# Two weight halves side by side in two buffers, or element by element in one

**Trace summary.** The page is one execution under the profiler, slowest core; times in us unless marked ns, Lnnn a source line. Parts: engine busy times, 40 slices in busy tenths (PEclk is TensorE's granted clock), DMA queues, the critical chain, the costliest instruction groups (busy, mean ns, idle before and its releaser), DMA issues.

```text
span 1544.1 us, 32221 instructions
## 1 busy us (share of the span) xinstructions
PE 1514.0 (98%) x12450; PEld 1508.2 (98%) x12450; DVE 893.1 (58%) x1056; ACT 693.0 (45%) x761; POOL 76.3 (5%) x144
## 2 busy tenths in 40 slices
PE   8999999999989999999999999999999999999997
PEld 8999999999988999999999999999999999999996
DVE  8646555756656544675665565663444656556554
ACT  7444444434444344444454444443333444444452
POOL 2000001001230000110000000000000000000000
PEclk9999999999999999999999999999999999999999
DMA  8867576556887665545577776775556565566552
GB/s 278 276 182 247 179 224 189 153 161 198 253 243 207 200 197 170 167 153 200 181 243 250 232 225 219 251 237 169 182 179 179 175 188 180 173 183 195 181 178 97
DMA packets 145108, 307.78 MB, mean 199 GB/s; under 512 B 10112, under 2 KB 10240, under 8 KB 144528
## 3 DMA queue, kind: packets, MB, share of 16 engines
q1 hardware_dynamic: 139120, 268.73, 56.6%
q0 software_dynamic: 5920, 38.12, 7.6%
HBM read 301.39 MB, written 26.38 MB: 212 GB/s over the span
## 4 chain that ended last, share of the span: by engine, by line
PE 95%; DVE 2%; DMA 1%; issue 1%; ACT 1%; SPq 0%; DVEq 0%; ACTq 0%
PE acc L917 31%; PE acc L918 31%; PE acc L919 31%; DMA raw<-w_in 1%; DVE w_lo L553 1%; PE side L1010 1%; PE side L989 1%; ACT w_hi L355 0%; DVE yg L894 0%; PE side L1001 0%; PE side L1057 0%; DVE gate_a L730 0%; DVE tf L803 0%; PE side L976 0%; DVE tf L807 0%
## 5 line engine op out<-in xcount | busy, mean ns | idle before, releaser
L553 DVE TENSOR_TENSOR w_lo<-raw,w_hi 128x1024 fp32r<-128x1024 f32 x503 | 616.8, 1235 | 535.2 <-ACT w_hi L355 532.8
L355 ACT ACTIVATE w_hi<-raw 128x1024 fp32r<-128x1024 f32 x503 | 529.5, 1058 | 728.9 <-PE acc L919 664.2
L917 PE MATMUL acc<-h_hi,w_hi 128*128 128x264 f32 x2872 | 823.6, 287 | 5.9 <-DVE gate_a L730 3.8
L918 PE MATMUL acc<-h_lo,w_hi 128*128 128x264 f32 x2872 | 818.2, 285 | 2.1 <-issue 2.1
L919 PE MATMUL acc<-h_hi,w_lo 128*128 128x264 f32 x2872 | 817.7, 285 | 0.0
L917 PEld LDWEIGHTS acc<-h_hi,w_hi 128*128 128x128 f32 x2872 | 541.3, 188 | 8.2 <-DVE gate_a L730 4.8
L918 PEld LDWEIGHTS acc<-h_lo,w_hi 128*128 128x128 f32 x2872 | 541.4, 189 | 2.4 <-issue 2.3
L919 PEld LDWEIGHTS acc<-h_hi,w_lo 128*128 128x128 f32 x2872 | 541.5, 189 | 0.0
L917 PE MATMUL acc<-f_hi,w_hi 128*128 128x264 f32 x704 | 201.3, 286 | 3.5 <-issue 3.5
L918 PE MATMUL acc<-f_lo,w_hi 128*128 128x264 f32 x704 | 200.8, 285 | 0.0
L919 PE MATMUL acc<-f_hi,w_lo 128*128 128x264 f32 x704 | 200.7, 285 | 0.0
(11 more groups left out here) (186 smaller groups left out, 841.1 us busy)
## 6 DMA issues: line engine op xcount, KB each, us to landing
raw<-w_in SPq DMA_DIRECT2D x183, 512.0 KB, 4.1
raw<-w_ffn_in SPq DMA_DIRECT2D x176, 512.0 KB, 4.2
raw<-w_ffn_down SPq DMA_DIRECT2D x88, 512.0 KB, 4.5
raw<-w_out SPq DMA_DIRECT2D x32, 512.0 KB, 4.6
s_kv<-cache POOLq DMA_DIRECT2D x16, 1020.0 KB, 8.8
raw<-w_conv_out SPq DMA_DIRECT2D x16, 512.0 KB, 4.7
raw<-w_attn_out SPq DMA_DIRECT2D x8, 512.0 KB, 3.8
s_kv<-cache POOLq DMA_DIRECT2D x8, 508.0 KB, 5.0
```

Of the source, the lines that this page charges most:

```text
L355: act.activation(w_hi[:, s % RING], raw[:, s % RING], ACT.Copy).then_inc(hi_ready, 1)
L553: dve.tensor_tensor(w_lo[:, s % RING], raw[:, s % RING], w_hi[:, s % RING].bitcast(F32), ALU.subtract).then_inc(lo_ready, 1)
L917: pe.matmul(out, w_hi[:, slot, k, cols], backwards(m_hi[:, kt + k, :]), start=first and k == 0, stop=False)
L918: pe.matmul(out, w_hi[:, slot, k, cols], backwards(m_lo[:, kt + k, :]), start=False, stop=False)
```

**Old kernel.**

| | us |
|---|---|
| median of 3 runs | 1541.17 (1539.62 to 1542.8) |
| profiled execution | 1545.92 |
| its span, first to last instruction | 1544.1 |
| TensorE matmul busy | 1514.0 (98%) |
| TensorE weight load busy | 1508.2 (98%) |
| VectorE busy | 893.1 (58%) |
| ScalarE busy | 693.0 (45%) |
| granted TensorE clock, share of full speed | 0.993 |

**Reference program.**

```python
h = rmsnorm(x, norm_mix)
parts = jnp.split(h @ w_in, IN_SPLITS, axis=-1)            # 2048 -> 11776
branch_a = (b_gate * conv_y) @ w_conv_out                  # 1024 -> 2048
branch_b = att.reshape(n, t, ATT_W) @ w_attn_out           #  512 -> 2048
x = x + (sigmoid(gate_a) * branch_a + sigmoid(gate_b) * branch_b) @ w_out
h = rmsnorm(x, norm_ffn)
up, gate = jnp.split(h @ w_ffn_in, 2, axis=-1)             # 2048 -> 2 x 5632
x = x + (silu(conv(gate) + ffn_conv_b) * up) @ w_ffn_down  # 5632 -> 2048
```

**Change tried.** The two buffers become one, `w_split`, with a last axis of two: element n of `w_hi` and element n of `w_lo` are neighbours. `w_hi` and `w_lo` are now views of it in which consecutive elements are 8 bytes apart where they were 4 bytes apart. The buffer takes as many bytes as the two before, so nothing behind it moves, and no instruction is added or removed.

```diff
         raw = place("raw", [P, RING, 2, GW])
-        w_hi = place("w_hi", [P, RING, 2, GW], F32R)
-        w_lo = place("w_lo", [P, RING, 2, GW], F32R)
+        w_split = place("w_split", [P, RING, 2, GW, 2], F32R)
+        w_hi, w_lo = w_split[:, :, :, :, 0], w_split[:, :, :, :, 1]
         h_at = cursor[0]
```

**Estimate beforehand.** The prediction took TensorE to bound the kernel. It summed 0 on TensorE and 0 to 3 us at the starts against 1541 us, giving likeliest 1541.5 us, range 1536 to 1565 us.

**After the run.** The edit hardly moved the run time (-0.22%).

The changed kernel takes 1538.9 us (median of 18 runs, 1534.18 to 1541.36) against 1542.36 us (18 runs, 1538.83 to 1545.38). The ratio is 0.9978, with a 95% interval of 0.9968 to 0.9989: faster by 3.4 us, between 1.7 and 4.9.

What follows compares the result with a forecast made beforehand.

Steps and rivals of the forecast that it cites:

- the pace of 121 ns to stay: TensorE's projection matmuls: each with its weight load keeps costing 121 ns at a step of two.
- 0 on TensorE: Term of the sum for TensorE's matmul stream: the change adds no time there, against 1541 us.
- the bytes that the weight load sweeps: TensorE's weight load: at a step of two it sweeps about the bytes the moving operand sweeps already, taken as bearable.
- a slower ScalarE and VectorE stay hidden: Weight splits: a tenth more each makes 0.23 us per chunk, hidden by the ring; only starts feel 0 to 3 us.
- The rival named: Weight load 10% longer sets TensorE's pace: 12 ns on each of some 12,000 projection matmuls, near 1690 us; no separate chance.

**Why the prediction was wrong.**

The prediction was no measurable change, 1541.5 us, with a chance of 0.08 for faster by over 0.2%; the kernel became 0.22% faster (ratio 0.9978, 0.9968 to 0.9989, so the 0.2% itself lies within the interval). The 1538.9 us lie inside the range of 1536 to 1565, but the direction was missed.

**The step that failed: "the pace of 121 ns to stay", and with it "0 on TensorE".** The pace was taken from one distance of 24 matmuls and treated as a property of the matmul, and the step was weighed by the bytes that the weight load sweeps, not by where its reads lie. The pace is a mean over four times that differ by up to 63 ns: chunks of 24 matmuls took 2.902, 2.953, 2.890 and 2.908 us in turn before, 2.933, 2.890, 2.893 and 2.903 us after. The mean per matmul fell from 121.4 to 121.0 ns; 33 ns less per four chunks makes 4.2 us over 503 chunks, against 3.4 us measured (1.7 to 4.9). That the forecast of 0 came this near is luck: the first of the four times rose by 31 ns and the second fell by 63, and nothing in the prediction says that the four would nearly cancel.

**The main cause is on TensorE: how the weight read and the activation read that run at the same time lie to each other in memory.** Four results show it. With one buffer in which the two halves alternate in blocks of 128 columns, so that the slots lie as in the changed kernel but the step is one, the four times of before came back to the nanosecond. With the split instructions of ScalarE and VectorE cut to one column per row, the four times of before and of after stayed as they were, so no meeting with these instructions makes them. In the kernel before every weight tile starts at the same place modulo 256 bytes, so its four times come with the place of the activations. With each weight row padded by 32 bytes, so that the weights move on modulo 256 as the activations do, the pattern of four went and nearly all running chunks took the same time, and this time hung on the place of the weights: 2.935 us with buffers starting 128 or 192 bytes later, 2.902 us with 64. That last kernel was forecast at a ratio of 0.9965 to the kernel before and came out at 0.9962 (0.9948 to 0.9976).

The Trainium skill ("TensorE: Matmul & The Clock Gate", Step-by-step: what each phase is for) speaks of two independent SBUF read ports, one for the streaming operand and one for the weights. The runs differ in so far as the timing is not independent: among the kernels with padded weight rows, a start of 64 instead of 128 bytes for the weight buffers alone took a chunk from 2.935 to 2.902 us, and the measurement decides.

What stays open: why a step of two yields just these four times. The runs show that the relation of the addresses matters, not which part of the memory two reads meet in. A forecast from single chunks of the kernel before, 2.89 and 2.95 us for the padded kernels with starts of 128 and 192, was wrong (2.935 in both).

**The step that held: a slower ScalarE and VectorE stay hidden.** The prediction allowed each a tenth more per chunk and put the cost at a few us at most. It is this extra tenth that stays hidden, and not the splits as a whole: with both cut to one column per row the kernel before took 1525.0 us in a single run, against 1543.8. ScalarE's copy went from 1058 to 1190 ns, 12%, VectorE's subtraction from 1235 to 1237. TensorE's matmuls sat idle for 1.5 us until VectorE's split before and for 1.6 after, so nothing came through. With the halves in blocks, at a step of one, ScalarE was back at 1057 ns, so the step is what costs there. The Trainium skill ("SBUF — State Buffer", Door 1: The DMA port swizzle) says that two accesses to a line of 16 bytes are enough for full bandwidth, which a step of two fp32 elements still gives; VectorE agrees, ScalarE's write does not. The write alone is only part of it: the first half copy of the first chunk (512 elements), which runs before VectorE and TensorE touch the weights, went from 630 to 658 ns, 4%. Where the rest of the 12% comes from stays open.

**The rival named: a weight load that takes 10% longer and sets the pace, 1690 us.** In the profile the load did get longer, 189 to 195 ns, and the pace became shorter all the same. The duration of an overlapped weight load was the wrong quantity; the distance of starts was the right one.

**What to carry to other kernels.**

Where TensorE's stream of matmuls sets the end, measure the pace from start to start over whole repeats and look for a pattern; if equal work takes unequal times in a fixed turn, look at the byte addresses of the operands that are read together. Here the start and pitch of a buffer were worth between +0.5% and -0.4% without one instruction more or less. Whoever weighs a change of layout by its access cost alone, or by one profiled span, misses effects of this size: the kernel before and the one with the halves in blocks kept the same four times, and their profiled spans were 1544.1 and 1536.3 us.

**What the runs showed of the hardware.**

- The steady pace of a weight load and a matmul of 264 columns repeats to about 1 ns per chunk of 24 and differs from chunk to chunk by a fixed pattern; the best chunk took 2.890 us (120.4 ns each), the worst 2.953 (123.0 ns).
- The pace follows the distance of the two read addresses modulo 256 bytes. With weight rows padded by 32 bytes, buffers that lie 0, 64, 128 and 192 bytes further on than in the kernel before gave chunks of 2.908, 2.902, 2.935 and 2.935 us; moving both reads on by 64 bytes from chunk to chunk changed nothing.
- ScalarE writes 1024 fp32r elements of a row in 1058 ns at a step of one and 1190 ns at a step of two, and 512 elements, with VectorE and TensorE not yet on the weights, in 630 and 658; VectorE takes 1235 and 1237 ns with one of two inputs and its output at a step of two.
